# Sample rows' expert unit at the end of the gather stream, third block's V sums in other PSUM banks

## The diff under test

The sample unit goes from place 27 to place 32, the last. Its routing on VectorE goes from the end of place 19 into place 30, in the slots of a prompt unit's routing; its spreading goes from place 22 into place 31, and its indices follow at the end of place 31. The end of the gather order becomes: V of unit 30, the first half of V of unit 31, U of the samples, the second half of V of unit 31, V of the samples. The third block's V sums use banks 4 to 7 instead of 0 to 3, and wait for the second trunk pass instead of the scaling of the second block; the scaling of blocks 1 and 2 (counted from 0) moves from the begin of places 18 and 26 to behind their third quarter, and the folds follow half a place later. The last block's scaling and fold now stand among the sample's V sums, and the sample rows are stored last.

```diff
@@ -51,7 +51,7 @@
 UNITS = T * PH // P
 RING_ROWS, MORE_ROWS = 6, 4
 MORE_UNIT = 18
-SAMPLES_AT = 27
+SAMPLES_AT = UNITS
 PLACES = UNITS + 1
 AT_A, AT_B, AT_O2, AT_SK, AT_SS, AT_MEAN, AT_NORM, AT_H2N, AT_PQ = 8, 16, 26, 36, 37, 38, 39, 41, 42
 HW = 64
...
@@ -408,6 +408,12 @@
     def slot(u):
         return u // PH, u % PH * TOPK
+
+    def sums_bank(b):
+        return 4 if b == 2 else 0
+
+    def fold_bank(b):
+        return 0 if b == 1 else 4
     def place(u):
         return u if u < SAMPLES_AT else u + 1
...
@@ -486,11 +492,10 @@
         for h in range(PH):
             sp.dma_start(hs_in[h * S:(h + 1) * S], scs[0:S, 2 * h:2 * h + 2, :]).then_inc(sample_rows_loaded, 16)
         for b in range(NB):
-            if b == NB - 1:
-                sp.wait_ge(sample_y_ready, 1)
-                sp.dma_start(y_sample[:, 0, :], g2s_rows[0:S, :]).then_inc(sample_y_stored, 16)
             sp.wait_ge(y_ready, b + 1)
             sp.dma_start(y_prompt[0, b * P:(b + 1) * P, :], y_rows).then_inc(y_stored, 16)
+        sp.wait_ge(sample_y_ready, 1)
+        sp.dma_start(y_sample[:, 0, :], g2s_rows[0:S, :]).then_inc(sample_y_stored, 16)
         sp.wait_ge(y_stored, 16 * NB)
         sp.wait_ge(sample_y_stored, 16)
...
@@ -572,13 +577,20 @@
         for p in range(2):
             for q in range(4):
                 u_gathers(p, q)
-        for p in range(2, PLACES):
+        for p in range(2, UNITS):
             for q in range(4):
                 v_gathers(p - 2, q)
                 u_gathers(p, q)
-        for p in range(PLACES - 2, PLACES):
-            for q in range(4):
-                v_gathers(p, q)
+        for q in range(4):
+            v_gathers(UNITS - 2, q)
+        for q in range(2):
+            v_gathers(UNITS - 1, q)
+        for q in range(4):
+            u_gathers(SAMPLES_AT, q)
+        for q in range(2, 4):
+            v_gathers(UNITS - 1, q)
+        for q in range(4):
+            v_gathers(SAMPLES_AT, q)
         pool.wait_ge(windows_stored, 16 * 6)
...
@@ -737,7 +749,8 @@
                 return
             act.wait_ge(rows_folded, b)
             act.wait_ge(y_stored, 16 * b)
-            act.activation(out, psum[:, 4:6, :], ACT.Copy).then_inc(y_ready, 1)
+            f = fold_bank(b)
+            act.activation(out, psum[:, f:f + 2, :], ACT.Copy).then_inc(y_ready, 1)
         def query_scores(m, h):
             if 2 <= m < 16:
...
@@ -805,19 +818,17 @@
                 place_gates(p - 1)
                 if p % PH == 3 and PH < p < 28:
                     rows_out(p // PH - 1)
-                if p == 21:
+                if p == SAMPLES_AT - 1:
                     act.wait_ge(sample_best_ready, 1)
                     act.activation(hs_best[0:PH * S], hs_best[0:PH * S], ACT.Exp).then_inc(best_exp_ready, 1)
             late_evacuations(k)
-            if k == 4 * (SAMPLES_AT - 2) + 1:
+            if k == 4 * (SAMPLES_AT - 4) + 1:
                 for i, dst in enumerate((xs_rows, g2s_rows)):
                     act.wait_ge(sample_x_ready, i + 1)
                     act.activation(dst[0:S, :].rearrange("p (a b) -> p a b", a=2), psum[0:S, 6:8, :], ACT.Copy).then_inc(sample_x_used, 1)
-            if k == 4 * (SAMPLES_AT - 1) + 3:
-                spread_rows(0, 4)
-            if k == 4 * SAMPLES_AT + 2:
-                spread_rows(4, S)
-        place_gates(PLACES - 1)
+            if k == 4 * SAMPLES_AT:
+                spread_rows(0, S)
+        place_gates(SAMPLES_AT)
         rows_out(NB - 1)
...
@@ -1146,7 +1157,7 @@
                 dve.wait_ge(y_ready, b)
             for i in range(4):
                 h = slice(i % 2 * 512, (i % 2 + 1) * 512)
-                dve.tensor_tensor(scaled[i], psum[:, i, :].rearrange("p (a b) -> p a b", a=2), g2b[:, h].rearrange("p (a b) -> p a b", a=2), ALU.mult).then_inc(sums_scaled, 1)
+                dve.tensor_tensor(scaled[i], psum[:, sums_bank(b) + i, :].rearrange("p (a b) -> p a b", a=2), g2b[:, h].rearrange("p (a b) -> p a b", a=2), ALU.mult).then_inc(sums_scaled, 1)
         HS = PH * S
...
@@ -1170,39 +1181,38 @@
             for q in range(4):
                 route_unit(u, q)
         for p in range(PLACES):
-            if p % PH == 2 and PH < p < 28:
-                scale_sums(p // PH - 1)
+            if p == PH + 2:
+                scale_sums(0)
             if p == 2 * PH:
                 wait_emptied(dve, ("h2n", NB, 1))
+            if p == SAMPLES_AT:
+                coefficients(UNITS - 1)
             for q in range(4):
                 dots(p, q)
-                if q == 0 and p - 1 == SAMPLES_AT:
-                    sample_coefficients()
-                elif q == 0 and p:
-                    coefficients(unit_at(p - 1))
-                if p + 2 < SAMPLES_AT:
+                if q == 0 and 0 < p < SAMPLES_AT:
+                    coefficients(p - 1)
+                if p + 2 < UNITS:
                     route_unit(p + 2, q)
-                elif p + 2 < PLACES and p + 2 > SAMPLES_AT:
-                    route_unit(unit_at(p + 2), q)
+                elif p == UNITS - 2:
+                    if q == 0:
+                        dve.wait_ge(sample_rows_loaded, 16 * PH)
+                    route_samples(q)
+                elif p == UNITS - 1 and q == 1:
+                    spread_samples()
                 late_work(4 * p + q)
-            if p == 19:
-                dve.wait_ge(sample_rows_loaded, 16 * PH)
-                for part in range(4):
-                    route_samples(part)
-            if p == 22:
-                spread_samples()
-            if p == 24:
+                if q == 2 and p in (2 * PH + 2, 3 * PH + 2):
+                    scale_sums(p // PH - 1)
+            if p == UNITS - 1:
                 dve.wait_ge(sample_turned, 1)
                 dve.tensor_copy(idx_s, psum[:, 6, 0:S])
                 dve.tensor_copy(gate_s, psum[:, 6, S:2 * S]).then_inc(sample_routed, 1)
-            if p == SAMPLES_AT + 3:
-                dve.wait_ge(sample_x_used, 2)
-                dve.wait_ge(sample_out_ready, 2)
-                out, add = g2s_rows[0:S].rearrange("p (a b) -> p a b", a=2), xs_rows[0:S].rearrange("p (a b) -> p a b", a=2)
-                link(dve.tensor_tensor(out, psum[0:S, 6:8, :], out, ALU.mult))
-                dve.tensor_tensor(out, out, add, ALU.add).then_inc(sample_y_ready, 1)
-        coefficients(UNITS - 1)
+        sample_coefficients()
         scale_sums(NB - 1)
+        dve.wait_ge(sample_x_used, 2)
+        dve.wait_ge(sample_out_ready, 2)
+        out, add = g2s_rows[0:S].rearrange("p (a b) -> p a b", a=2), xs_rows[0:S].rearrange("p (a b) -> p a b", a=2)
+        link(dve.tensor_tensor(out, psum[0:S, 6:8, :], out, ALU.mult))
+        dve.tensor_tensor(out, out, add, ALU.add).then_inc(sample_y_ready, 1)
     @block.tensor
...
@@ -1513,8 +1523,14 @@
         def combine(u, f):
             b, n = u // PH, 2 * u + f
             if n % 16 == 0:
-                if b:
-                    pe.wait_ge(sums_scaled, 4 * b)
+                if b == 2:
+                    for key, _ in plan[-BANKS:]:
+                        wait_emptied(pe, key)
+                    pe.wait_ge(emptied_by_act, turn[("rows", 0, 1)])
+                elif b == 3:
+                    pe.wait_ge(y_ready, 2)
+                elif b:
+                    pe.wait_ge(sums_scaled, 4)
                 else:
                     for i in range(4):
                         wait_emptied(pe, plan[max(j for j in range(len(plan)) if bank_of[j] == i)][0])
...
@@ -1528,7 +1544,7 @@
                     for g in range(2):
                         ps = slice(g * HW, (g + 1) * HW)
                         for i, r in enumerate(pair):
-                            ins = pe.matmul(psum[i * HW:(i + 1) * HW, 2 * g + h, :], diags[n % 4][ps, k + i, :],
+                            ins = pe.matmul(psum[i * HW:(i + 1) * HW, sums_bank(b) + 2 * g + h, :], diags[n % 4][ps, k + i, :],
                                             v_rows[v_buf[r]][ps, h * 512:(h + 1) * 512],
                                             start=first, stop=last, skip_group_check=True)
                 ins.then_inc(v_used, 2)
...
@@ -1552,7 +1568,7 @@
             if b > 1:
                 pe.wait_ge(y_ready, b)
             for h in range(2):
-                o = begin(("rows", 0, h)) if b == 0 else psum[:, 4 + h, :]
+                o = begin(("rows", 0, h)) if b == 0 else psum[:, fold_bank(b) + h, :]
                 for g in range(2):
                     pe.matmul(o.rearrange("p (a b) -> p a b", a=2), halves_on[:, (1 - g) * HW:(3 - g) * HW], scaled[2 * g + h],
                               start=(g == 0), stop=False, skip_group_check=True)
...
@@ -1570,7 +1586,7 @@
                     if t:
                         pe.wait_ge(sample_h_used, 2 * t + h - 1)
                     else:
-                        pe.wait_ge(sample_x_used, 2)
+                        pe.wait_ge(sample_routed, 1)
```

(41 more changed lines are left out.)

## The program it belongs to

```python
# PEER tail of the layer, per token row t (520 rows: 512 prompt, 8 sample)
def peer_ffn(h, w_q, sub_keys, u_tab, v_tab):
    q = (hf @ w_q).reshape(T, PEER_HEADS, 2, PEER_DQ // 2)          # 8 heads, two halves
    sc = jnp.einsum('thcd,hcnd->thcn', q, sub_keys)                # 128 keys per half
    s_half, i_half = lax.top_k(sc, 16)
    cand = (s_half[:, :, 0, :, None] + s_half[:, :, 1, None, :]).reshape(T, 8, 256)
    best, pos = lax.top_k(cand, 16)
    expert = ia * 128 + ib                                         # one of 16384 experts
    gate = jax.nn.softmax(best, axis=-1)
    act = jax.nn.gelu(jnp.einsum('td,thkd->thk', h, u_tab[expert]))
    return jnp.einsum('thk,thkd->td', gate * act, v_tab[expert])

# merge_and_channel_mix, for the prompt and the sample rows alike
x  = x + g1 * (merged @ w_out)
h2 = rms_norm(x, norm2_g) * (1 + sc2) + sh2
y  = x + g2 * peer_ffn(h2, ...)
```

## The kernel as it stood

| what | before |
| --- | --- |
| time, median of 3 runs | 1910.24 us (1908.02 to 1910.49) |
| profiled execution: its time | 1913.8 us |
| profiled execution: its span | 1911.9 us |
| busy in the span: PE, DVE, POOL, ACT | 69%, 58%, 58%, 14% |
| U gathers, V gathers | 520 and 520, 1.03 and 1.05 us of POOL each |
| share of GpSimd in the chain that ended last | 36% |
| DMA moved | 639.21 MB, mean 334 GB/s |

### Profiler output for the unedited kernel

The page is one execution under the profiler, slowest core; times in us unless marked ns, Lnnn a source line. Parts: engine busy times, 40 slices in busy tenths (PEclk is TensorE's granted clock), DMA queues, the critical chain, the costliest instruction groups (busy, mean ns, idle before and its releaser), DMA issues.

```text
span 1911.9 us, 19507 instructions
## 1 busy us (share of the span) xinstructions
PE 1327.0 (69%) x7067; PEld 672.8 (35%) x7067; DVE 1108.7 (58%) x2613; ACT 258.6 (14%) x489; POOL 1108.0 (58%) x1066
## 2 busy tenths in 40 slices
PE   5999899896778857645877655556555547764567
PEld 3547667585344423213444211111111112211122
DVE  5013331267656667767557667767777666686540
ACT  2114430221111100111111101000000011100000
POOL 1201000036766677765677777777777777777773
PEclk8999897798799978788889876676667788777769
DMA  9334143869999999997999999999999999999996
GB/s 329 109 100 148 60 137 110 306 244 318 374 372 403 373 399 405 400 404 277 387 371 379 389 408 397 400 377 404 355 407 407 406 405 408 408 370 362 388 409 268
DMA packets 196265, 639.21 MB, mean 334 GB/s; under 512 B 21856, under 2 KB 23188, under 8 KB 196042
## 3 DMA queue, kind: packets, MB, share of 16 engines
q0 software_dynamic: 154992, 550.65, 74.6%
q1 hardware_dynamic: 41178, 87.31, 13.1%
HBM read 634.09 MB, written 3.59 MB: 334 GB/s over the span
## 4 chain that ended last, share of the span: by engine, by line
POOL 36%; PE 30%; DMA 15%; issue 12%; DVE 4%; ACT 2%; SPq 0%; DVEq 0%; POOLq 0%; ACTq 0%
POOL arena L543 36%; PE psum L1227 12%; DMA arena<-in_peer_v,arena 10%; PE psum L1531 7%; PE psum L1291 5%; DMA arena<-in_peer_u,arena 3%; PE psum L1245 1%; ACT arena L591 1%; DVE arena L1121 1%; DMA arena<-in_w_ada 1%; ACT arena L643 1%; PE psum L1318 1%; DMA arena<-in_w_in 1%; PE psum L1557 0%; DMA arena<-in_x_sample 0%
## 5 line engine op out<-in xcount | busy, mean ns | idle before, releaser
L1531 PE MATMUL psum<-arena 64*64 64x512 f32 x4096 | 665.9, 800 | 489.3 <-DMA arena<-in_peer_v,arena 474.6
L1121 DVE CUSTOM_DVE_ANT_0 arena<-arena 128x1024 f32<-128x1024 f32 x520 | 635.1, 1227 | 431.1 <-DMA arena<-in_peer_u,arena 413.4
L543 POOL DMA_INDIRECT arena<-in_peer_v,arena x520 | 548.3, 1054 | 228.2 <-issue 145.0
L543 POOL DMA_INDIRECT arena<-in_peer_u,arena x520 | 533.9, 1027 | 227.7 <-issue 155.4
L1531 PEld LDWEIGHTS psum<-arena 64*64 64x64 f32 x4096 | 202.6, 179 | 931.3 <-issue 914.2
L1227 PE MATMUL psum<-arena 128*128 128x264 f32 (+3 forms) x1620 | 382.7, 394 | 15.3 <-ACT arena L591 15.0
L1227 PEld LDWEIGHTS psum<-arena 128*128 128x128 f32 (+1 forms) x1620 | 304.2, 194 | 92.3 <-issue 41.7
L591 ACT ACTIVATE arena<-psum 128x512 f32<-128x512 f32 (+9 forms) x219 | 91.7, 447 | 492.1 <-PE psum L1227 281.1
L728 ACT ACTIVATE arena<-arena 128x16 f32<-128x16 f32 x32 | 6.9, 217 | 836.6 <-DVE arena L1121 836.6
L1291 PE MATMUL psum<-arena 128*128 128x512 f32 (+3 forms) x240 | 88.5, 528 | 2.9 <-DMA arena<-in_w_in 2.9
L1291 PEld LDWEIGHTS psum<-arena 128*128 128x128 f32 (+1 forms) x240 | 40.7, 172 | 49.9 <-issue 42.9
(11 more groups left out here) (197 smaller groups left out, 852.0 us busy)
## 6 DMA issues: line engine op xcount, KB each, us to landing
arena<-in_w_ada SPq DMA_DIRECT2D x12, 2048.0 KB, 12.3
arena<-in_w_in SPq DMA_DIRECT2D x10, 2048.0 KB, 14.6
arena<-in_peer_wq SPq DMA_DIRECT2D x8, 2048.0 KB, 14.2
arena<-in_peer_u,arena POOLq DMA_INDIRECT x520, 6.6
arena<-in_peer_v,arena POOLq DMA_INDIRECT x520, 7.1
arena<-in_w_out SPq DMA_DIRECT2D x4, 2048.0 KB, 14.2
arena<-in_w_branch_attn SPq DMA_DIRECT2D x4, 1024.0 KB, 11.4
arena<-in_w_branch_pool SPq DMA_DIRECT2D x2, 2048.0 KB, 12.0
```

The source lines that it names most:

```text
L543: pool.indirect_dma_start(out=rows_to, out_offset=None, in_=table[0], in_offset=bass.IndirectOffsetOnAxis(ap=index, axis=0)).then_inc(land ...
L1121: dve.tensor_tensor_reduce(rows_r, rows_r, h, 1.0, 0.0, ALU.mult, ALU.add, total).then_inc(u_used, 1)
L1531: ins = pe.matmul(psum[i * HW:(i + 1) * HW, 2 * g + h, :], diags[n % 4][ps, k + i, :], v_rows[v_buf[r]][ps, h * 512:(h + 1) * 512], start= ...
```

## Timing with the edit

Faster: a run takes 0.56% less time than it did.

| what | before | changed |
| --- | --- | --- |
| time, median of 5 runs each | 1910.24 us (1908.02 to 1911.81) | 1899.36 us (1897.0 to 1900.48) |
| ratio to before, 95% interval | | 0.9944 (0.993 to 0.9959) |
| span of the profiled execution | 1911.9 us | 1897.4 us |
| busy in the span: PE, DVE, POOL, ACT | 69%, 58%, 58%, 14% | 69%, 58%, 57%, 14% |
| U gathers, V gathers, of POOL each | 1.03 and 1.05 us | 1.02 and 1.03 us |

The change makes the kernel 10.9 us faster; 18 us were forecast. (The profiled execution of before took 1913.8 us, more than any of the five, so the spans differ by more than the medians.)

What follows compares the result with a forecast made beforehand. The prediction took the stream of gathers to bound the kernel where the change acts. Its terms, 6.2 + 11.3 + 6.5 - 6 = 18 us, took 1910.2 to 1892 us, with a range of 1881 to 1904 us.

Steps and rivals of the forecast that it cites:

- the stretches at 381 and 360 GB/s: 1300 to 1400 and 1700 to 1800 us, against 406 GB/s undisturbed; losses of 6.2 and 11.3 us should both go.
- U buffers come free late: At 1300 to 1400 us: the samples' routing on 64 partitions delays VectorE, so U buffers free late; 6.2 us.
- TensorE's sums wait for the samples' V rows: At 1700 to 1800 us: TensorE sums the samples' V rows between prompt units, waiting on landings; 11.3 us.
- The moved scaling and the other banks are worth nothing: Scaling and V-sum banks: priced at nothing because the stretch from 1500 to 1600 us shows the full rate.
- Picking the first four sample rows comes back as a stall of 6 us: Between V sums when only V is streamed: four picks take TensorE 7.5 us, mostly returning as a 6 us stall.
- The tail gets 6.5 us shorter: Behind the last landing: 15.7 us before, about 9 us after, with four short sums, two vector operations, a small store.

## Review

### Why the prediction was right on the direction and the places, and too high on the size

The main cause of the measured gain: in the kernel before, three pieces of work held up the stream of gathers, and the change takes them out of its way. Gathers are counted from 0 in order of issue, and one fetches 128 rows. The samples' routing behind place 19 cost 5 to 6 us (gathers 624 to 650: 38.5 and 39.7 us in two traces of before, 33.6 changed), the sample unit at place 27 cost 7 to 12 us (gathers 884 to 962: 113.0 and 107.9 us before, 100.6 changed), and the scaling of the second block at place 18 cost 5 to 8 us (gathers 546 to 598: 72.5 and 75.3 us before, 67.7 changed). Against either trace these are 21 to 22 us, of which 8 to 9.5 are given back: 2 us behind the later scaling and fold of the third block, 5 us at the picking of sample rows, 0 to 2 us in the tail, which runs from the last gather's start to the end. The medians moved by 10.9 us.

At the first two places the gathers themselves were longer: one that starts while VectorE runs a dot (the product of a gathered U row with its token) took up to 1.99 us, and one without a dot 0.94. At place 18 GpSimd stood still for 3.8 us, waiting for TensorE's sums, which waited for the scaling; the rest of the loss there is longer gathers too.

The steps of the prediction, one by one:

- *The stream of gathers bounds the kernel, and the stretches at 381 and 360 GB/s are what the change gives back, 6.2 and 11.3 us.* Right in place and near in size: 5 to 6 and 7 to 12 us, and both stretches rose to 403 and 404 GB/s. In the changed kernel with the routing alone put back behind place 19, gathers 624 to 650 took 38.7 us again, with seven of 26 gathers over 1.4 us. That the sizes came out near does not bear out the reasons given for them, as they were read from the GB/s, which are the same whatever the reason.
- *The reasons given for these losses: U buffers come free late, and TensorE's sums wait for the samples' V rows.* The first is wrong, and the second is at most a part. GpSimd was idle no longer than its usual 0.30 us ahead of the gathers there. The gathers themselves were longer, because VectorE, late after extra work, ran its dots back to back, and a gather that starts in a dot mostly ends about 0.8 us after the dot's end. In the kernel before with the routing taken out of place 29, which has 24 gathers where others have 32, the loss there shrank by 3 to 8 us though the sample sums stayed where they were; of the 4.6 us left, 2.85 were one gather that took 3.79 us, behind VectorE's last addition of the sample rows.
- *The moved scaling and the other banks are worth nothing, as the stretch from 1500 to 1600 us shows the full rate.* This step failed: that stretch holds the scaling of the third block (1574.68 us), and the one that cost something, of the second block, was at 1235.60 us. There TensorE waited 8.7 us for VectorE's scaling and GpSimd 3.8 us behind it. In the changed kernel with this part alone undone, gathers 546 to 598 took 73.0 us instead of 67.7, and gathers 858 to 884 33.4 instead of 35.5, a net 3 us.
- *Picking the first four sample rows comes back as a stall of 6 us.* Right: TensorE was taken for 7.4 us from 1826.43 us on, GpSimd waited 4.49 us ahead of its gather at 1836.04 us, and gathers 962 to 1039 took 103.9 us instead of 98.5 and 99.0. In two other kernels with the picks in this place they took 106.4 and 106.2 us.
- *The tail gets 6.5 us shorter, as the prompt's fold hides behind the sample's last rows and only four short sums follow the last landing.* This is the term that was mis-sized: it measured 0 to 2 us longer. The sums are not short. The sums of four sample rows take 7.0 us of TensorE (L1559, x16), those of a pair of the prompt's gathered V rows 1.95 us; so TensorE, not the landings, sets the new tail, with 7.0 us of sample sums, 5.4 us of fold and another 7.0 us of sample sums in a row. With half of the sample sums left out the tail fell from 24.2 to 16.6 us. The sizes could be read in the trace before, where two sample rows took 3.60 us at 1698 us and 5.15 us at 1706 us.

With 0 in place of 6.5 for the tail the prediction's sum is 11.5 us, and the 3 us of the scaling make it 14.5, against 11.5 and 14 in the traces and 10.9 in the medians. The two misses, the tail too high and the scaling at nothing, pull opposite ways; that they partly cancel in the forecast of 18 us is luck.

On the long gathers the Trainium skill, page "SBUF — State Buffer", section "Who interferes with whom", says that a VectorE instruction with two SBUF inputs contends with a GpSimd instruction that reads SBUF, and that the order of issue decides which of the two blocks the other. The traces agree as far as the gather goes: in the kernel before, from 1050 us on, a gather takes 0.95 us on average where no dot runs, 1.73 us if it starts in a dot's first tenth, 1.50 us in its fifth tenth and 1.00 us in its last three tenths. They do not show the reverse for a gather's whole length: dots start while a gather runs and still take 1.23 us, and the only longer ones, up to 1.30 us, start within 0.04 us of a gather's start.

### What to carry to other kernels

Look first at whether the engine that issues gathers is idle or busy in a slow stretch: here no idle time and longer instructions meant contention, not a missing buffer, and it helped to keep VectorE from falling behind at a place of the stream with fewer gathers than usual. Price a tail by summing what each engine has to do in it one after another, from rows of the same shapes: work that hides behind landings still takes its turn on the engine. And test an "it is worth nothing" against the stretch where the piece of work lies, not against a quiet neighbour.

### What the runs showed of the hardware

A gather issued by GpSimd that starts inside a running dot of VectorE, which reads two SBUF operands, is longer: 1.97 to 1.99 us about 0.05 us into the dot, 0.94 us if none runs. In a near tie the gather can also come first: at 1701.97 us, 0.04 us behind a dot's start, it took 0.94 us and the dot 1.29 instead of 1.22. A two-input addition (L1203) holds a gather up as well, and the gather that met it took 2.64 to 3.79 us, as it waited for one or two dots behind it too.

A gather and its issue take 1.24 us (0.94 and 0.30). Where dots came every 1.15 us, two gathers followed each other 2.28 us apart (1703.21 and 1705.49 before); where they came every 1.28 us, gathers took 0.97 to 0.98 us and followed each other 1.27 and 1.28 us apart (1229.80, 1231.07 and 1232.35). A drain behind every dot, meant to let gathers through, made the dots' pace and that of the gathers among them 1.37 us, and the kernel 2% slower.
